# A two-layer attention and recurrence kernel: the merge's tokens and left weights loaded during the last block-sparse sample

## The chip, the cores and the metric

The program runs on one core of a Trainium2 chip, in one launch. The metric is the device time of one execution in microseconds; the time given for a kernel is the median of several runs.

## What is computed

Two layers over one prompt of 512 tokens and eight samples of 8 new tokens each, model width 1024, all in float32. The first layer projects its input with `w_in_ab` to queries, keys, values and gates, attends in several ways (dilated windows; compressed, selected and windowed blocks against paged caches), and merges. The merge is the part that the change is mostly about:

```python
def ab_merge(o_a, o_cmp, o_slc, o_win, ga, gb, gl, w_out, dtype):
    g = jax.nn.sigmoid(gl).reshape(B, T, 3, H_KV_B, R_B, 1)
    o_b = g[:, :, 0] * o_cmp + g[:, :, 1] * o_slc + g[:, :, 2] * o_win
    h = jnp.concatenate([o_a.reshape(B, T, -1) * jax.nn.silu(ga), o_b.reshape(B, T, -1) * jax.nn.silu(gb)], axis=-1)
    return jnp.einsum('bte,ed->btd', h.astype(dtype), w_out)
```

`h` has 2048 columns, `w_out` is 2048 by 1024. The output is added to the scaled input and normalized; the second layer (a gated recurrence over 16 heads, with its own projections) follows. Both layers also return states: rows of caches shifted by 8 and the new rows behind them.

## The kernel before, in words

The program is a row of blocks, each with a hand-written instruction list per engine and semaphores between them; all engines meet at a block's end. `build` (L3275) sets them up: `turn_tokens` transposes the input, `project_ab` projects it, `attend_prompt` and `attend_and_compress` follow, `attend_sample_b` does the block-sparse attention of the samples, `merge` the output projection and norm, `recurrence` and `project_out` the second layer. Nearly all loads are issued by SP, in the order written, on one queue.

**Start.** `turn_tokens` (L106) loads the identity, five row tiles of x, the weights of the first unit of `project_ab` in one DMA (`ahead`), and five small loads of the page table. TensorE transposes the tiles in groups of four, VectorE copies each group out of PSUM (L149, ten copies), and at the end computes `page_idx` from the page table (L153). In `project_ab` (L175) TensorE first makes the samples' rows of unit 0 (L380) and then products by blocks (L389 and L395, a Strassen-like scheme); GpSimd makes sums of the weights (L598) and VectorE sums of the tokens (L562) for them.

**The last samples.** `attend_sample_b` (L1812) handles samples 0 to 7, two in flight. Keys and values lie in two sets of buffers in turn: the even samples' in `late`, a buffer of 4 MB, the odd samples' in two of the three arenas. SP's list (L1889 on): for each sample the loads of its window, then the store of the results of the sample two before (`store`, L1899); then `ahead`, which loads the first quarter of the prompt's merged heads from DRAM (`scratch_h`, 4 of 16 tiles of 128 by 512) and as much of the left half of `w_out` into the third arena; then the stores of samples 6 and 7. TensorE makes six of the merge's matmuls with these at the end (L975).

**The merge.** `merge` (L979) computes the prompt's 512 by 2048 times 2048 by 1024 product by one level of a Strassen-Winograd scheme: tokens in two halves of 256, heads in an early and a late half of 8 tiles, columns in LEFT and RIGHT. It has seven products of 16 matmuls each (A is tokens, B is weights): P1 = A11 B11, C11 = A12 B21 added to it, P5 = S1 T1, C12, P6, P7 and P4. S1 to S4 are sums of token blocks, T1 to T4 of weight blocks, all made by VectorE. A 128x512 matmul in float32 shows as two records of PE in the trace. T1 = B12 - B11 is written over B11 and T2 over it again:

```python
        T1, T2, T3, T4 = B11, B11, B12, B21
```

so T1 has to wait until `acc_s`, the product of the samples' 64 rows, which reads B11, is done (`ys_done`). Those 64 rows are not in `scratch_h`: the block reads six inputs of 64 by 1024 and the small `gl` back from DRAM (L1057, L1058) after the stores of the last samples have landed (`rows_stored`). ScalarE's list is in this order:

```python
                act.wait_ge(in_ready, 16 * 7)
                nc.scalar.activation(sig[:, :, :], ins[:, 0:2, :], ACT.Sigmoid).then_inc(sig_ready, 1)
                nc.scalar.activation(sgl[:, :, :], gl[:, :, :], ACT.Sigmoid).then_inc(sig_ready, 1)
                for t in range(2):
                    act.wait_ge(p1_done, t + 1)
                    nc.scalar.copy(first[t], acc_a[t][:, :]).then_inc(first_copied, 1)
```

The `first` copies (L1091) keep P1, which C11 then adds to in the same banks, so C11 waits for them. VectorE gates and adds the branches of the samples' rows (L1147 to L1153), GpSimd does the other half (L1120); both wait for the sigmoids. Then VectorE makes S1, S3, S2, S4 (L1128, L1129) and T1 (L1133). TensorE's order (L1254 on) is P1, C11, the transposes of the samples' rows (L1274), their product (L1282), P5, C12, the turn of the normalized sample rows, P6, P7, turns, P4, turns. SP's order (L1051 on): rest of the upper left weights, tokens of heads 4 to 7, then the inputs of the samples, tokens of heads 8 to 15, lower left weights (two loads of 64 partitions), upper right, lower right (two of 64), x, constants, the constants of the recurrence, and two early pairs of cache rows (8 MB each, DRAM to DRAM, L3390). The output tokens transposed go to `x1T`, which the recurrence reads.

## Time and profile before

| | |
|---|---|
| median of 3 runs | 1973.15 us (1972.31 to 1977.8) |
| profiled execution | 1970.12 us, span 1968.3 us |
| mean granted TensorE clock | 0.977 |
| TensorE busy | 1853.9 us (94%) |
| VectorE busy | 1148.2 us (58%) |
| ScalarE busy | 773.4 us (39%) |
| GpSimd busy | 391.0 us (20%) |
| DMA | 443.35 MB, mean 225 GB/s |

The profiled execution's own time is 1.8 us above its span and 3.0 us below the median of the runs. TensorE carries the program; the other engines' shares are averages over stages in which each is at times what TensorE waits for. Times in the views count from the span's start: `turn_tokens` ends at about 16, `attend_sample_b` at about 1116, `merge` at about 1263. PE is TensorE's matmuls, PEld its weight loads, DVE VectorE, ACT ScalarE, POOL GpSimd, SPq the DMA issues of SyncE. PEclk 1.00 is TensorE's 2.4 GHz, 0.50 its 1.2 GHz.

### The profile page before, as it was taken

Reading aid. Unit: us, or ns where it says so; the run is one execution under the profiler, and the core shown is the slowest. Engines: PE = TensorE matmul, PEld = TensorE weight load, DVE = VectorE, ACT = ScalarE, POOL = GpSimd, SP = SyncE. Lnnn points to the kernel's source line nnn. Section 1 sums busy time; section 2 is a strip of 40 time slices with the busy share of each in tenths; the row PEclk is TensorE's granted clock in tenths of the full one; section 3 lists DMA queues with packets and bytes.
Section 4 is the critical chain, followed back from the end, with each engine's and each line's share of the span. In section 5 each row is a group of like instructions: output and inputs, shape, how many; then the busy total and the mean of one; then the engine's idle time right before and its main releaser. Section 6 shows DMA issues by size and latency. Waiting matters only on the chain. (4 is left out here: it accounts for less than half of the span.)

```text
span 1968.3 us, 45788 instructions
## 1 busy us (share of the span) xinstructions
PE 1853.9 (94%) x18642; PEld 1390.3 (71%) x18642; DVE 1148.2 (58%) x2781; ACT 773.4 (39%) x1641; POOL 391.0 (20%) x424
## 2 busy tenths in 40 slices
PE   7999999999997999999889869999999999999998
PEld 7988888876776777777466524577777777777533
DVE  3111131147884444442776247589889898898565
ACT  0000011148883443443376410135455555564500
POOL 5442333335770000000545010000000000000000
PEclk9999999999998999999799989999999999999999
DMA  7243322436248999996565599699999999994231
GB/s 185 82 155 90 81 79 69 79 78 175 65 172 246 411 385 370 385 376 268 202 244 199 180 273 327 186 325 307 344 341 309 349 330 306 336 326 139 73 117 43
DMA packets 223663, 443.35 MB, mean 225 GB/s; under 512 B 60352, under 2 KB 181712, under 8 KB 206816
## 3 DMA queue, kind: packets, MB, share of 16 engines
q1 hardware_dynamic: 216000, 364.57, 57.4%
q0 software_dynamic: 7456, 75.86, 10.5%
q8 instruction: 150, 2.46, 0.5%
q14 instruction: 57, 0.47, 0.1%
HBM read 413.70 MB, written 165.23 MB: 294 GB/s over the span
## 5 line engine op out<-in xcount | busy, mean ns | idle before, releaser
L2502 PE MATMUL three<-x1T,arena 128*128 128x288 f32 x768 | 202.1, 410 | 1.4 <-PEq L1049 0.9
L2502 PEld LDWEIGHTS three<-x1T,arena 128*128 128x128 f32 x768 | 145.8, 192 | 41.2 <-issue 1.1
L2825 POOL TENSOR_TENSOR rec_v_own<-rec_sV,row_own 64x512 f32<-64x512 f32 x16 | 23.5, 1469 | 679.4 <-ACT rec_sV L2757 679.4
L598 POOL TENSOR_TENSOR late<-late 128x512 f32<-128x512 f32 (+2 forms) x76 | 111.8, 1471 | 211.6 <-PE pab_bZ L380 120.8
L1653 DVE COPY sa_kT<-sa_bT 128x512 f32<-128x512 f32 x80 | 55.2, 689 | 91.8 <-PE sa_bT L1509 91.7
L879 ACT ACTIVATE ap_sc<-ap_sc,ap_nmax 128x256 f32<-128x256 f32 (+1 forms) x192 | 106.3, 556 | 4.3 <-DVE ap_nmax L903 4.2
L903 DVE CUSTOM_DVE_ANT_0 ap_sc<-ap_bS,ap_bias 128x256 f32<-128x256 f32 (+1 forms) x192 | 86.0, 485 | 15.4 <-DMA ap_bias<-in_bias_p 8.8
L1653 ACT COPY sa_kT<-sa_bT 128x512 f32<-128x512 f32 x80 | 46.9, 586 | 93.9 <-PE sa_bT L1509 93.7
L938 POOL TENSOR_SCALAR ap_sc<-ap_sc,ap_rden,sgl 128x256 f32<-128x256 f32 (+3 forms) x128 | 76.4, 606 | 29.7 <-DVE ap_rden L911 29.7
L1672 DVE COPY sa_xT<-sa_bT 128x512 f32<-128x512 f32 x64 | 43.8, 684 | 65.8 <-PE sa_bT L1574 65.5
L465 ACT COPY zs<-pab_bZ 128x128 f32<-128x128 f32 (+2 forms) x22 | 6.4, 290 | 174.5 <-PE pab_bZ L380 174.5
L2502 PE MATMUL three<-x,arena 128*128 128x288 f32 x256 | 69.5, 415 | 0.6 <-DVE rec_qq L2927 0.6
L1588 PE MATMUL sa_bH<-sa_xT,late 64*128 64x128 f32 x1024 | 66.0, 277 | 4.0 <-issue 3.6
L1588 PE MATMUL sa_bH<-sa_xT,sa_w1v 64*128 64x128 f32 x1024 | 65.3, 276 | 1.5 <-issue 0.8
L1509 PE MATMUL sa_bT<-ident,arena 64*128 64x64 f32 x1280 | 57.6, 229 | 9.6 <-ACT sa_pT_new L1664 2.5
L1588 PEld LDWEIGHTS sa_bH<-sa_xT,late 64*128 64x128 f32 x1024 | 60.5, 188 | 8.4 <-issue 7.9
L2502 PEld LDWEIGHTS three<-x,arena 128*128 128x128 f32 x256 | 47.8, 192 | 24.6 <-issue 12.4
L1509 PEld LDWEIGHTS sa_bT<-ident,arena 64*128 64x128 f32 x1280 | 51.3, 143 | 18.6 <-issue 16.7
L1588 PEld LDWEIGHTS sa_bH<-sa_xT,sa_w1v 64*128 64x128 f32 x1024 | 60.3, 188 | 5.6 <-issue 5.0
L389 PE MATMUL pab_bA<-xT,late 128*128 128x256 f32 x256 | 62.1, 386 | 0.0
L2932 DVE RECIPROCAL rec_sf<-rec_sf 128x576 f32<-128x576 f32 x16 | 60.0, 3753 | 0.6
L1672 ACT COPY sa_xT<-sa_bT 128x512 f32<-128x512 f32 x64 | 37.7, 588 | 51.6 <-PE sa_bT L1574 51.3
(593 smaller groups left out, 4503.1 us busy)
## 6 DMA issues: line engine op xcount, KB each, us to landing
out<-in_cache_a_k SPq DMA_DIRECT2D x8, 8160.0 KB, 29.0
out<-in_cache_a_v SPq DMA_DIRECT2D x8, 8160.0 KB, 29.2
arena<-in_cache_a_k SPq DMA_DIRECT2D x40, 1024.0 KB, 9.2
arena<-in_cache_a_v SPq DMA_DIRECT2D x40, 1024.0 KB, 9.5
arena<-in_w_in_c SPq DMA_DIRECT2D x64, 512.0 KB, 7.0
late<-in_w_in_ab SPq DMA_DIRECT2D x128, 64.0 KB, 2.3
late<-in_w_in_ab SPq DMA_DIRECT2D x8, 1024.0 KB, 5.2
ap_bias<-in_bias_p SPq DMA_DIRECT2D x16, 512.0 KB, 3.9
```

The source lines that it names most:

```text
L389: last = nc.tensor.matmul(bank[:, 0:HALF], left[:, k, 0:n], right[:, k, :], start=(first and k == 0), stop=(k == 3), skip_group_check=True)
L598: nc.gpsimd.tensor_tensor(to, a, b, op).then_inc(sums, 1)
L879: nc.scalar.activation(at, at, ACT.Exp, bias=nmax[:, i % RING, h:h + 1], scale=-1.0, accum_out=den[:, i % RING, h:h + 1]).then_inc(exp_don ...
L903: nc.vector.tensor_tensor_reduce(out=sc[i % RING][h][:, 0:cols], in0=bS[i % 2][h][:, 0:cols], in1=bias[grp % 2][:, h, SEQ - cols:SEQ], sca ...
L938: nc.gpsimd.tensor_scalar(at, at, rden[:, i % RING, h:h + 1], gate, ALU.mult, ALU.mult).then_inc(p_ready, 1)
L1509: last = nc.tensor.transpose(pair[half][:, n * HD:(n + 1) * HD], ring[at % RING][r, t, j * P:(j + 1) * P], ident[r, r])
L1588: last = nc.tensor.matmul(bH[g][:, 0:P], w1[i % 2][r, EACH * f + j, :], xT[r, n % QUARTERS, j, :], start=(f == 0 and j == 0), stop=(f == Q ...
L1653: copy(to, bT[n % 2][half][:, :].rearrange("p (j t k) -> p j t k", j=4, t=2)).then_inc(copied[half], 1)
L1672: copy(xT[:, n % QUARTERS, :, HD * half:HD * half + HD], bT[m % 2][half][:, :].rearrange("p (c n) -> p c n", n=HD)).then_inc(copied[half], 1)
L2502: last = nc.tensor.matmul(grouped(bank[:, 0:NT_HALF]), left[:, k, :], right[:, k, :, :], start=(first and k == 0), stop=(k == 3), skip_gro ...
L2825: nc.gpsimd.tensor_tensor(v_own[:, :, :], sV[0:TS, :].unsqueeze(1).broadcast_to([TS, HALF_NB, P]), row_own[:, :].unsqueeze(2).broadcast_to ...
L2932: line(nc.vector.reciprocal(sf[:, :], sf[:, :]))
```

## The change

- `turn_tokens`: the copies of the transposed tiles are split, the lower half on VectorE and the upper on ScalarE. The page table's loads and `page_idx` move to `project_ab` (behind the loads of unit 1 on SP; on VectorE into unit 1). The first unit's weights come in four loads, and the first product waits for them one by one.
- `late` is no buffer of its own any more but the first 4 MB of `oT`, the home of the recurrence's outputs, which so is set aside from the start.
- `attend_sample_b`: behind the store of sample 6 SP waits until seven of the eight samples are through with their values (`o_done`), and loads the rest of the upper left weights and the tokens of heads 4 to 15 into `late` (`load_merge_late`); then, when the last sample's keys are turned, the lower left weights into an arena in eight loads of 128 partitions (`load_merge_lower`). The store of sample 7 comes behind them.
- `merge`: those loads are gone from its list; the lower right weights too come in eight loads of 128 partitions. VectorE makes S1 and S3 ahead of the samples' rows. T1 gets a place of its own in `x1T`; the wait for `ys_done` moves from T1 to T2, and ScalarE waits for T2 before it writes `x1T`.

```diff
--- before.py
+++ after.py
@@ turn_tokens
-        turn_done, copied, ident_ready, pages_ready = (s.sem(n) for n in ("turn_done", "copied", "ident_ready", "pages_ready"))
+        turn_done, ident_ready = s.sem("turn_done"), s.sem("ident_ready")
+        copied = [s.sem(f"copied{half}") for half in range(2)]
...
-                for to, what in page_loads:
-                    sp.dma_start(to, what, allow_slow_non_contiguous=True).then_inc(pages_ready, 16)
...
-                        if t >= 4:
-                            pe.wait_ge(copied, t - 3)
+                        if m >= 2:
+                            pe.wait_ge(copied[half], m - 1)
...
-                    for half in range(2):
-                        t = 2 * m + half
-                        dve.wait_ge(turn_done, t + 1)
-                        nc.vector.tensor_copy(xT[:, 4 * half:4 * half + 4, m * P:m * P + n],
-                                              turned[t % 4][:, :, 0:n]).then_inc(copied, 1)
-                idx, pages, per, rest = page_rows
-                dve.wait_ge(pages_ready, 16 * len(page_loads))
-                nc.vector.tensor_scalar(idx[:, :], pages[:, :], float(per), rest[:, 0:1], ALU.mult, ALU.add).then_inc(copied, 1)
-                dve.wait_ge(copied, 2 * len(rows) + 1)
-
-
+                    dve.wait_ge(turn_done, 2 * m + 1)
+                    nc.vector.tensor_copy(xT[:, 0:4, m * P:m * P + n], turned[2 * m % 4][:, :, 0:n]).then_inc(copied[0], 1)
+                dve.wait_ge(copied[0], len(rows))
+
+            @block.scalar
+            def _(act):
+                for m, r in enumerate(rows):
+                    n = r.shape[0]
+                    act.wait_ge(turn_done, 2 * m + 2)
+                    nc.scalar.copy(xT[:, 4:8, m * P:m * P + n], turned[(2 * m + 1) % 4][:, :, 0:n]).then_inc(copied[1], 1)
+                act.wait_ge(copied[1], len(rows))
...
@@ project_ab
+            if u == 0:
+                for piece in first_pieces:
+                    engine.wait_ge(piece, 16)
...
                 load(1)
+                for to, what in page_loads:
+                    sp.dma_start(to, what, allow_slow_non_contiguous=True).then_inc(pages_ready, 16)
                 s.clear_last(sp)
...
+                        if u == 0:
+                            pe.wait_ge((first_pieces + [main_in])[k * FIRST_PIECES // KD], 16)
...
+                    if (u, i) == (1, 2):
+                        row, pages, per, rest = page_rows
+                        dve.wait_ge(pages_ready, 16 * len(page_loads))
+                        line(nc.vector.tensor_scalar(row[:, :], pages[:, :], float(per), rest[:, 0:1], ALU.mult, ALU.add))
...
@@ beside merge
+def merge_late(h, w_rows, late):
+
+    left, tokens = merge_late_places(late)
+    return [(left, w_rows[MERGE_AHEAD * P:MERGE_HALF * P, 0:512].rearrange("(k p) c -> p k c", p=P)),
+            (tokens[:, 0:4, :], h[4:8].rearrange("k p t -> p k t")), (tokens[:, 4:12, :], h[8:16].rearrange("k p t -> p k t"))]
+
+
+def merge_lower_rows(w_rows, k, c):
+
+    return w_rows[1024:2048, c].rearrange("(g k p) c -> k g p c", g=KVB, p=HD)[k]
+
+
+def merge_late_places(late):
+
+    n = (MERGE_HALF - MERGE_AHEAD) * 512
+    return late[:, 0:n].rearrange("p (k c) -> p k c", c=512), late[:, n:n + (16 - MERGE_AHEAD) * SEQ].rearrange("p (k t) -> p k t", t=SEQ)
...
@@ merge
-        left_rest, right_upper = s.sb("left", [P, HALF_K - AHEAD, 512]), s.sb("right", [P, HALF_K, 512])
+        left_rest, tokens_rest = merge_late_places(late)
+        right_upper = s.sb("right", [P, HALF_K, 512])
         left_lower, right_lower = (a[:, :].rearrange("p (k c) -> p k c", k=HALF_K) for a in arena[1:3])
-        tokens_rest = s.sb("hT", [P, 16 - AHEAD, SEQ])
...
-        T1, T2, T3, T4 = B11, B11, B12, B21
+        T1_home = x1T[:, :, :].rearrange("p k t -> p (k t)")[:, 0:HALF_K * 512].rearrange("p (k c) -> p k c", c=512)
+        T1, T2, T3, T4 = [T1_home[:, k, :] for k in range(HALF_K)], B11, B12, B21
...
-                sp.dma_start(left_rest[:, :, :], w_rows[AHEAD * P:HALF_K * P, LEFT].rearrange("(k p) c -> p k c", p=P)).then_inc(left_in[0], 16)
-                sp.dma_start(tokens_rest[:, 0:4, :], h[4:8].rearrange("k p t -> p k t")).then_inc(tokens_in[0], 16)
                 rows_stored(sp)
...
-                sp.dma_start(tokens_rest[:, 4:12, :], h[8:16].rearrange("k p t -> p k t")).then_inc(tokens_in[1], 16)
-                for g in range(KVB):
-                    sp.dma_start(left_lower[HD * g:HD * g + HD, :, :], lower_rows(g, LEFT)).then_inc(left_in[1], 16)
-                sp.dma_start(right_upper[:, :, :], w_rows[0:HALF_K * P, RIGHT].rearrange("(k p) c -> p k c", p=P)).then_inc(right_in[0], 16)
-                for g in range(KVB):
-                    sp.dma_start(right_lower[HD * g:HD * g + HD, :, :], lower_rows(g, RIGHT)).then_inc(right_in[1], 16)
+                sp.dma_start(right_upper[:, :, :], w_rows[0:HALF_K * P, RIGHT].rearrange("(k p) c -> p k c", p=P)).then_inc(right_upper_in, 16)
+                for k in range(HALF_K):
+                    sp.dma_start(right_lower[:, k, :], merge_lower_rows(w_rows, k, RIGHT)).then_inc(right_lower_in, 16)
...
                 norm.scalar(act, 0, n)
+                act.wait_ge(t2_ready, 1)
                 turn_in(0)
...
+                a11, a12, a21, a22 = fours(0, 0), fours(1, 0), fours(0, 1), fours(1, 1)
+                s1 = [S1[:, 0:4, :], S1[:, 4:8, :]]
+                dve.wait_ge(ahead_in, 32)
+                dve.wait_ge(tokens_first_in, 16)
+                dve.wait_ge(tokens_last_in, 16)
+                token_sum(s1, a21, a22, ALU.add).then_inc(s1_ready, 1)
+                dve.wait_ge(s1_ready, 1)
+                token_sum(a21, a11, a21, ALU.subtract).then_inc(s3_ready, 1)
+                dve.wait_ge(s3_ready, 1)
 
                 dve.wait_ge(sig_ready, 2)
...
-                a11, a12, a21, a22 = fours(0, 0), fours(1, 0), fours(0, 1), fours(1, 1)
-                s1 = [S1[:, 0:4, :], S1[:, 4:8, :]]
-                dve.wait_ge(ahead_in, 32)
-                dve.wait_ge(tokens_in[0], 16)
-                dve.wait_ge(tokens_in[1], 16)
-                token_sum(s1, a21, a22, ALU.add).then_inc(s1_ready, 1)
-                dve.wait_ge(s1_ready, 1)
-                token_sum(a21, a11, a21, ALU.subtract).then_inc(s3_ready, 1)
-                dve.wait_ge(s3_ready, 1)
                 dve.wait_ge(p1_done, 2)
                 token_sum(a11, s1, a11, ALU.subtract).then_inc(s2_ready, 1)
                 dve.wait_ge(s2_ready, 1)
                 dve.wait_ge(c11_done, 2)
                 token_sum(a12, a12, a11, ALU.subtract).then_inc(s4_ready, 1)
-                dve.wait_ge(left_in[0], 16)
-                dve.wait_ge(right_in[0], 16)
-                dve.wait_ge(ys_done, 1)
+                dve.wait_ge(left_rest_in, 16)
+                dve.wait_ge(right_upper_in, 16)
                 weight_sum(T1, B12, B11).then_inc(t1_ready, 1)
...
                 dve.wait_ge(t1_ready, 1)
-                dve.wait_ge(right_in[1], 32)
+                dve.wait_ge(right_lower_in, 16 * HALF_K)
+                dve.wait_ge(ys_done, 1)
                 weight_sum(T2, B22, T1).then_inc(t2_ready, 1)
...
-                dve.wait_ge(left_in[1], 32)
+                dve.wait_ge(left_lower_in, 16 * HALF_K)
...
-                pe.wait_ge(left_in[0], 16)
-                pe.wait_ge(tokens_in[0], 16)
+                pe.wait_ge(left_rest_in, 16)
+                pe.wait_ge(tokens_first_in, 16)
...
-                pe.wait_ge(tokens_in[1], 16)
-                pe.wait_ge(left_in[1], 32)
+                pe.wait_ge(tokens_last_in, 16)
+                pe.wait_ge(left_lower_in, 16 * HALF_K)
...
@@ attend_sample_b
                 ahead(sp)
-                for b in (NB - 2, NB - 1):
-                    store(b)
+                store(NB - 2)
+                sp.wait_ge(o_done, NB - 1)
+                ahead_late(sp)
+                wait_turns(sp, "K", NB - 1, QUARTERS - 1)
+                ahead_lower(sp)
+                store(NB - 1)
...
@@ build
+        oT = keep(top, "oT", [P, HC, TOK])
         with ExitStack() as until_merge:
-            late = keep(until_merge, "late", [P, 8 * D_MODEL])
+            late = oT[:, :, :].rearrange("p h t -> p (h t)")[:, 0:8 * D_MODEL]
...
-                    first_unit = [(to, what, w_first_in) for to, what in
-                                  ab_loads(d["w_in_ab"], AB_UNITS[0], main[:, 0:4096].rearrange("p (k c) -> p k c", k=KD))]
-                    turn_tokens(nc, x_rows, xT, ident, d["ident"], page_loads, (idx, pages, per, rest), first_unit)
-                    n_moved, move_rows, all_moved, all_published, z_stored = project_ab(nc, xT, main, w_first_in, d["w_in_ab"], d["z"], qT, hT, kv, kv_b, sgl, cmp_weights, pe_bias, pTc, vd, zs,
-                                        ident, d, moved)
+                    first_unit = [(to[:, 2 * k:2 * k + 2], what[:, 2 * k:2 * k + 2], w_first_in[k]) for to, what in
+                                  ab_loads(d["w_in_ab"], AB_UNITS[0], main[:, 0:4096].rearrange("p (k c) -> p k c", k=KD)) for k in range(FIRST_PIECES)]
+                    turn_tokens(nc, x_rows, xT, ident, d["ident"], first_unit)
...
+                def load_merge_late(sp):
+                    for (to, what), arrived in zip(merge_late(d["h"], w_out_ab, late), merge_late_in):
+                        sp.dma_start(to, what).then_inc(arrived, 16)
+
+                def load_merge_lower(sp):
+                    to = arena[1][:, :].rearrange("p (k c) -> p k c", c=512)
+                    for k in range(MERGE_HALF):
+                        sp.dma_start(to[:, k, :], merge_lower_rows(w_out_ab, k, slice(0, 512))).then_inc(merge_late_in[3], 16)
...
-        oT = keep(top, "oT", [P, HC, TOK])
```

SP's list at the end of `attend_sample_b` and the start of `merge`. Before (names beginning with mab_ and arena are buffers of the merge, sb_ob a sample's results, scratch_h the prompt's merged heads in DRAM, in_w_out_ab the weights):

```order
L3365 DMA arena<-scratch_h 128x4x512
L1899 DMA scratch_ocmp<-sb_ob 16x8x64
L1899 DMA scratch_owin<-sb_ob 16x8x64
L1052 DMA mab_left<-in_w_out_ab 128x4x512
L1053 DMA mab_hT<-scratch_h 128x4x512
L1057 DMA mab_ins<-scratch_z 64x1024 x2
L1058 DMA mab_gl<-scratch_z 64x48
L1059 DMA mab_hT<-scratch_h 128x8x512
L1061 DMA arena<-in_w_out_ab 64x8x512 x2
L1062 DMA mab_right<-in_w_out_ab 128x8x512
L1064 DMA arena<-in_w_out_ab 64x8x512 x2
```

And after the change:

```order
L3400 DMA arena<-scratch_h 128x4x512
L1928 DMA scratch_owin<-sb_ob 16x8x64
L3407 DMA oT<-in_w_out_ab 128x4x512
L3407 DMA oT<-scratch_h 128x4x512
L3407 DMA oT<-scratch_h 128x8x512
L3412 DMA arena<-in_w_out_ab 128x1x512 x8
L1928 DMA scratch_ocmp<-sb_ob 16x8x64
L1087 DMA mab_ins<-scratch_z 64x1024 x2
L1088 DMA mab_gl<-scratch_z 64x48
L1089 DMA mab_right<-in_w_out_ab 128x8x512
L1091 DMA arena<-in_w_out_ab 128x1x512 x8
```

Eleven loads (three and eight) now stand ahead of the stores of the last sample, and nothing but the samples' inputs ahead of the right weights in the merge.

VectorE's list at the start of `merge`, before (w_out_rows holds S1, mab_sig and mab_ins are the samples' rows):

```order
L1147 TENSOR_TENSOR mab_sig<-mab_sig,mab_ins 64x1024
L1150 TENSOR_TENSOR mab_ins<-mab_ins,mab_sgl 64x1024 x3
L1153 TENSOR_TENSOR mab_ins<-mab_ins,mab_sig 64x2x8x64
L1128 TENSOR_TENSOR w_out_rows<-arena,mab_hT 128x1024
L1129 TENSOR_TENSOR w_out_rows<-mab_hT 128x1024
L1128 TENSOR_TENSOR arena<-arena 128x4x256
L1133 TENSOR_TENSOR arena<-mab_right,arena 128x512 x4
L1133 TENSOR_TENSOR mab_left<-mab_right,mab_left 128x512 x4
```

And after the change:

```order
L1156 TENSOR_TENSOR w_out_rows<-arena,oT 128x1024
L1157 TENSOR_TENSOR w_out_rows<-oT 128x1024
L1156 TENSOR_TENSOR arena<-arena 128x4x256
L1185 TENSOR_TENSOR mab_sig<-mab_sig,mab_ins 64x1024
L1191 TENSOR_TENSOR mab_ins<-mab_ins,mab_sig 64x2x8x64
L1156 TENSOR_TENSOR arena<-w_out_rows,arena 128x4x256
L1161 TENSOR_TENSOR x1T<-mab_right,arena 128x512 x4
L1161 TENSOR_TENSOR x1T<-mab_right,oT 128x512 x4
```

The four sums of S1 and S3 now stand ahead of the samples' rows, and T1 goes to x1T instead of over its operand.

## Rows read from the trace of the kernel before

**Rows 1.** Windows: busy us of each engine, granted clock, DMA share, GB/s.

```profile
1104.00:1113.00 9.00, 9.00 (x200) 6.95 (x200) 2.37 (x9) 4.91 (x14) 0.00 (x0) 1.00 0.01 2
1300.00:1400.00 100.00, 100.00 (x785) 78.16 (x784) 88.77 (x178) 50.69 (x77) 4.70 (x3) 1.00 1.01 328
```

**Rows 2.** Waits from 1104 to 1240: total us, times, longest.

```profile
PE begun L1233 <- DMA arena<-in_w_out_ab: 12.9, 1, 12.9
PE mab_acc_b L1233 <- DVE mab_left L1133: 5.2, 1, 5.2
```

**Rows 3.** Timeline of PE in the merge: start, us, instructions [idle before].

```profile
1116.31 1.96 PE L1255 MATMUL begun<-arena 128*128 128x512 f32 x4 [0.30 <-PEq L1884]
1124.59 9.75 PE L1233 MATMUL begun<-mab_left,mab_hT 128*128 128x512 f32 x16 [6.32 <-DMA mab_hT<-scratch_h]
1147.26 15.53 PE L1233 MATMUL begun<-arena,mab_hT 128*128 128x512 f32 x32 [12.93 <-DMA arena<-in_w_out_ab]
...
1183.70 5.78 PE L1233 MATMUL mab_acc_b<-arena,w_out_rows 128*128 128x512 f32 x8 [5.19 <-DVE mab_left L1133]
...
1199.62 13.90 PE L1233 MATMUL mab_acc_b<-arena,mab_hT 128*128 128x512 f32 x32
```

**Rows 4.** Timeline of ACT and DVE in the merge.

```profile
1132.30 1.91 ACT L1087 ACTIVATE mab_sig<-mab_ins 64x2048 f32<-64x2048 f32 x1 [14.74 <-DMA mab_gl<-scratch_z]
1134.25 1.04 ACT L1091 COPY w_out_rows<-begun 128x512 f32<-128x512 f32 x2
1134.37 1.22 DVE L1147 TENSOR_TENSOR mab_sig<-mab_sig,mab_ins 64x1024 f32<-64x1024 f32 x1 [20.67 <-ACT mab_sgl L1088]
...
1147.07 1.21 DVE L1128 TENSOR_TENSOR w_out_rows<-arena,mab_hT 128x1024 f32<-128x1024 f32 x1
...
1178.65 2.50 DVE L1133 TENSOR_TENSOR arena<-mab_right,arena 128x512 f32<-128x512 f32 x4 [13.39 <-PE begun L1282]
```

**Rows 5.** Timeline of SP's DMA issues.

```profile
1102.01 0.60 SPq L1899 DMA_DIRECT2D scratch_owin<-sb_ob  x1
...
1121.23 0.60 SPq L1058 DMA_DIRECT2D mab_gl<-scratch_z  x1
...
1122.53 7.41 SPq L1061 DMA_DIRECT2D arena<-in_w_out_ab  x2
```

**Rows 6.** DMA issues from 1070 to 1200: KB each, median us to landing.

```profile
scratch_oslc<-sb_ob SPq DMA_DIRECT2D x3, 32.0 KB, 1.9
...
mab_gl<-scratch_z SPq DMA_DIRECT2D x1, 12.0 KB, 11.0
```

**Rows 7.** Windows while mab_ins, tokens of heads 8-15, lower left weights moved.

```profile
1125.00:1132.00 7.00, 7.00 (x11) 2.74 (x11) 0.00 (x0) 0.00 (x0) 0.00 (x0) 0.65 1.03 219
1133.00:1137.00 4.00, 1.34 (x4) 0.27 (x2) 2.59 (x2) 2.29 (x4) 2.58 (x1) 0.97 1.06 387
1138.00:1146.00 8.00, 0.00 (x0) 0.00 (x0) 7.83 (x6) 0.00 (x0) 3.06 (x1) 0.50 1.06 217
```

**Rows 8.** The start: timelines of DVE, POOL, PE, SP, and two landings.

```profile
15.99 0.23 DVE L153 TENSOR_SCALAR page_idx<-pages,place_in_page 128x8 int32<-128x8 int32 x1 [2.89 <-DMA place_in_page<-in_block_of_page]
...
16.83 11.47 POOL L598 TENSOR_TENSOR late<-late 128x816 f32<-128x816 f32 x4 [16.39 <-POOLq L115]
...
35.21 1.95 POOL L598 TENSOR_TENSOR gT<-arena 128x816 f32<-128x816 f32 x1
...
28.45 3.00 PE L395 MATMUL pab_bC<-late,xT 128*128 128x204 f32 x16 [1.13 <-POOL late L598]
...
3.07 0.77 SPq L120 DMA_DIRECT2D t_x<-in_x_sample  x1
3.88 0.59 SPq L122 DMA_DIRECT2D late<-in_w_in_ab  x1
...
late<-in_w_in_ab SPq DMA_DIRECT2D x1, 1632.0 KB, 11.1
t_x<-in_x_sample SPq DMA_DIRECT2D x1, 256.0 KB, 7.6
```

31 lines of the change are left out of this document (18 added, 13 removed).

## The prediction

> **What bounds the kernel now.** I read the waits of the stretch around the merge first, then the engines' timelines there, then the transfers, and last the start of the program.
>
> TensorE is full for most of the program: in a stretch of the recurrence it is busy 100 of 100 us at the full clock, 2.4 GHz, although the DMA engines are full too [rows 1]. So time can be saved only where TensorE stands still, and the merge is the densest such place. It stands still three times: 6.3 us for the second quarter of the tokens (heads 4 to 7) [rows 3], 12.9 us for the lower left weights and 5.2 us for the difference T1 [rows 2]. All the while before them, from 1104 to 1113, the DMA engines moved nothing [rows 1]: the loads of the merge are issued only when the last sample is over, at 1116.3 [rows 3].
>
> In the chain of products of the merge [rows 3], the first product (P1) runs from 1124.59, the second (C11) from 1147.26 for 15.53 us, the sample rows and their product follow, then P5 from 1183.70 to 1199.62, then C12 for 13.90 us. C12 has 32 records like C11 and P5 and is the only one that runs at the full clock throughout, so 13.9 us is what 32 such records cost without a wait. P1 has 16 and took 9.75 where half of C12 is 6.9; each of the others lost about 2 us to the 1.2 GHz level after a standstill.
>
> **A bound that hides behind.** With the loads moved, the next thing C11 waits for is not a DMA of its own. It starts only when ScalarE has copied P1 out, and ScalarE does that after its two sigmoids, which wait for the seven small inputs (mab_ins, mab_gl): they begin at 1132.30, the copies at 1134.25 [rows 4]. These inputs are read back from DRAM after the last sample's results have been stored, and the change can't move them ahead. So their landing sets the new start.
>
> **The loads.** The change issues 1+1+2 MB behind the store of sample 6, whose last issue began at 1102.01 [rows 5], and 2 MB of lower left weights in eight pieces behind them, all ahead of the store of sample 7. Loads into 128 partitions move 387 GB/s, those into 64 partitions 217 (the lower weights of before) to 219 (mab_ins) [rows 7]. The new pieces fill 128 partitions, so I take 387 for all 6.29 MB: 16.3 us. With first data some 1.9 us after the issue at 1102.6 (what a lone small store takes to land [rows 6]), the four loads land by about 1120.8. Does the SP queue get through its issues? In the merge it was held up, 7.41 us for two issues [rows 5], with 5.8 MB issued and, by the rate, under 2 MB of them moved: about 4 MB outstanding. Here 4.2 MB are out at 1104.5 and the pieces follow as data land, by about 1110, ahead of the last store, which comes some 2 us before the stage begins. So I cost the issues at nothing: the last sample's products cover them. The store of sample 7 does pay. Its 96 KB stand behind the loads and land near 1122, not at about 1117.
>
> The inputs wait for that store. Before, the last was issued at 1121.23 [rows 5] and landed 11.0 us later [rows 6], at 1132.2, after queueing behind 2 MB; their 1.57 MB took 7.8 us from the moment the tokens had landed (1124.6). Now the queue ahead of them is empty: 1122 + 1.9 + 7.8 gives 1131.7. That is only 0.6 us sooner than 1132.3. Bounds: 1127, if the loads go at the best rate and the store lands at once, and 1136, if the issues hold SP back.
>
> **The merge, term by term.**
> 1. P1 needs nothing more once the stage begins. It runs at the full clock behind the four leftover records [rows 3], from 1118.3 to 1125.2. Its two waits are gone, but C11 doesn't start at its end.
> 2. C11 starts at 1131.7 + 1.95 (sigmoids, 1132.30 to 1134.25) + 0.5 (first copy) = 1134.1 against 1147.26: **13.1 us** gained. The two sigmoid results also start VectorE's chain (1134.37 to 1147.07, 12.7 us [rows 4]), now 1133.7 to 1146.4. TensorE needs its end when C11 is over. I leave C11 at 15.5 us, since it again follows a standstill (of 9 us, at which the clock fell before); bounds 13.9 and 17.4. It ends at 1149.6, so 3.2 us cover the chain.
> 3. The first four token sums (S1, S3) move ahead of that chain on VectorE, 4 times 1.2 us [rows 4], into the time in which it waits for the sigmoids: nothing. S2 and S4 stay behind the chain.
> 4. T1 is written to a place of its own, so it needn't wait for the sample product, which reads the weights it overwrote. Its eight differences take 5.0 us (four took 2.50) [rows 4], after S4 of 2.4 us: 1149.6 + 7.4 = 1157.0. The sample product ends 15.8 us after C11 as before (1162.79 to 1178.6), at 1165.4. T1 is ready 8.4 us ahead of it; the upper right weights it needs land by about 1137. **5.2 us** gained.
> 5. Without that standstill P5 takes 13.9 rather than 15.9 us: **2.0 us**.
> 6. C12, P6, P7, P4 and the norms keep their distances: T2 now waits for the sample product, which is over some 20 us earlier; the added wait on ScalarE (x1T is T1's home until T2 is made) stands ahead of the copies of the sample rows, behind C12. T2 is ready about 9 us before C12 ends. Nothing.
> The loads behind (upper right, lower right in eight pieces, x) end about 20 us earlier as well, since 6.3 MB left the stretch and the lower halves go at the whole rate instead of half. So the 16 MB of cache rows behind them keep their distance to the recurrence's weights. Sum of the merge: 20.3.
>
> **The start of the program.** TensorE's third product there (28.45) follows at once on GpSimd's four weight sums, 11.47 us from 16.83 [rows 8]. They start when the first block ends, and that ends with page_idx, which waited until 15.99 for a load. The change takes that off and splits the ten copies between VectorE and ScalarE, so the block would end near 12, when the last rows of x, issued at 3.07 and landed 7.6 us later, are turned. But the sums need the whole first weights, issued at 3.88 and landed 11.1 us later, at 15.0 [rows 8], whether in one load or four. So 1.8 us of start. The four sums took 2.87 us each; the same operation later takes 1.95 [rows 8]. VectorE's sums, which ran beside them, now start nearly 3 us before. Between no change and 3.7 us I take 1.8. Against it stands TensorE: it does its first product while the pieces land, then waits for GpSimd, so some of the 1.2 GHz level may fall on records that count now. None to 3 us; 0.6 taken. **3.0 us** gained (bounds 5.5 gained, 1.2 lost). The page loads go behind the second weights on SP, and their row on VectorE is one short instruction in a stretch where it waits: nothing.
>
> The eight and four pieces are a choice that could cost. The trace: the six inputs of 256 KB, issued back to back at 0.6 us each up to 1121.23 [rows 5], took with the small seventh 7.8 us, which is their bytes by the rate and little more, so queued pieces overlap [rows 6, 7]. The Trainium skill, "SBUF — State Buffer", section "The DMA setup-cost knee", reckons about 2 us per transfer besides its bytes and advises the largest single transfer. Applied to each queued piece, that would put eight times 2 us on the lower weights and leave almost nothing of the gain; the row speaks against reading it so.
>
> **Sum.** 20.3 + 3.0 = 23.3 us. The profiled execution took 1970.12 us (span 1968.3), so 1946.8 by its own measure. The median of the runs shown is 3.0 us above it, and the forecast is for such a median: 1949.8.
>
> **The rivals.**
> - *The inputs land sooner.* If the store isn't held up by the loads, they land at 1127, and C11 starts 4.7 us earlier; the chain on VectorE then ends at 1141.7, still in time. 1945. For it: the store is under 2% of the bytes, and a lone one lands in 1.9 us. Against it: it is issued last, on the same queue.
> - *The early loads go at half rate or hold SP.* 217 GB/s for 6.29 MB is 29 us: landed at 1133.5, store at 1135, inputs at 1144.5, C11 at 1147. Term 2 is gone, terms 4 and 5 stay with the start: 10.2 us, 1963. Against it: the halved rate goes with 64 partitions in both rows.
> - *Each piece costs what a lone transfer does,* 1.9 us [rows 6]: 15 us on the lower weights and so on the inputs, C11 at 1149, and some 6 us lost at the start by the first weights. -1.9+7.2-5.8: 1973.6. That is the skill's rule above read to the letter.
> - *The change doesn't do what it says:* the wait ahead of the new loads (seven of eight samples' products done) is met only near the last sample's end. All lands 11 us later: C11 at 1145, 12 us gained in all, 1961.
> - *Given back.* The gain dwindles in the recurrence, whose DMA share is 1.01 [rows 1]. Any amount; about 1962. Against it: TensorE isn't seen to wait for a load there.
> - *Slower.* The same place, further: the cache rows now meet the weight loads of the heads at another phase, and each of 16 heads waits for its weights. It decides from 1.5 us a head (24 us); at 3 us it is 48, so 1998. Against it: the stretch starts with the same distances.
>
> **How the numbers follow.** Forecast 0.66; sooner 0.11; half rate 0.10; pieces 0.03; late wait 0.03; given back 0.05; slower 0.02. The likeliest case alone spans 1943.5 to 1955, by the bounds of the inputs' landing, C11 and the start; to hold 8 in 10 with part of the half rate, the range is 1943.5 to 1961. A run of this kernel can tell 0.3% (5.9 us) from no change. Faster by more: 0.66 + 0.11 + 0.10 + 0.03 + 0.03 of what is given back = 0.93. Same: the pieces and the rest, 0.05. Slower 0.02.
>
> **What would show it.** In the profile after: P1 starting with no wait for a DMA and 16 records in 6.9 us; an idle stretch of about 9 us ahead of C11 put down to ScalarE, whose sigmoids start near 1128.7 in that profile's time (3 us earlier start); no idle ahead of P5, and T1's differences ahead of the end of the sample product; DMA engines full from 1101 on; TensorE's third product near 25.5. It is wrong if C11 starts sooner than ScalarE's copy allows in this order, if the store of sample 7 lands before the loads, if P5 still waits, or if the distance from the merge's end to the program's end has changed by more than 2 us.

## The result, and the profile after

The changed kernel took **2008.85 us**, the median of 4 runs (2004.85 to 2013.89), against 1975.47 of the kernel before (4 runs, 1972.31 to 1980.8): a ratio of 1.0167 (1.0133 to 1.0202). It is slower by some 33 us where 1949.8 was forecast. The profiled execution took 2004.85 us with a span of 2003.1, 34.8 us longer than the span before.

First the page's strips in 40 slices, the busy share of TensorE and VectorE, TensorE's granted clock and the DMA engines:

```profile
span 2003.1 us, 45804 instructions
...
PE   8999999989988999998998358999999999999998
...
DVE  3211131158874444434766144588989889888565
...
PEclk9999999999998999998999688999999999999999
DMA  6333323354259999997565239799999999995131
```

A hole stands in TensorE's row at slices 23 and 24 (1102 to 1202 us), and the DMA row reads 2 and 3 right there. That is the thing to ask about in a stage that waits for loads: TensorE stands still and the DMA engines look idle too. The windows of that stretch (columns as in [rows 1]) say more:

```profile
1098.00:1109.00 11.00, 10.72 (x205) 7.66 (x205) 2.60 (x10) 4.79 (x14) 0.00 (x0) 1.00 1.01 361
1112.00:1136.00 24.00, 0.00 (x0) 0.00 (x0) 0.00 (x0) 0.00 (x0) 0.00 (x0) 0.52 0.13 51
...
1170.00:1200.00 30.00, 18.42 (x72) 7.89 (x70) 16.48 (x18) 1.20 (x4) 0.00 (x0) 0.86 0.14 52
```

Up to 1109 the early loads go as forecast, 361 GB/s with all 16 DMA engines busy. Then, for 24 us, no compute engine does anything and the DMA engines move 51 GB/s at a share of 0.13, which is 2/16 = 0.125. The third row has the same share and rate. What moves there is told by SP's timeline (start, us, issues):

```profile
1096.14 0.60 SPq L1928 DMA_DIRECT2D scratch_owin<-sb_ob  x1
1096.78 0.59 SPq L3407 DMA_DIRECT2D oT<-in_w_out_ab  x1
1097.41 1.06 SPq L3407 DMA_DIRECT2D oT<-scratch_h  x2
1098.58 39.39 SPq L3412 DMA_DIRECT2D arena<-in_w_out_ab  x8
1138.01 4.99 SPq L1928 DMA_DIRECT2D scratch_ocmp<-sb_ob  x1
...
1143.68 0.60 SPq L1928 DMA_DIRECT2D scratch_owin<-sb_ob  x1
1151.96 1.13 SPq L1087 DMA_DIRECT2D mab_ins<-scratch_z  x2
...
1156.96 35.12 SPq L1091 DMA_DIRECT2D arena<-in_w_out_ab  x8
```

The three early loads are issued in 1.7 us. The eight pieces of the lower left weights (L3412) then hold SP's queue for 39.39 us, 4.9 us each, and behind them stand the three stores of sample 7, the last of which ends the block. The eight pieces of the lower right weights (L1091) do the same for 35.12 us. TensorE pays at both places (timeline, columns as in [rows 3]):

```profile
1108.45 1.98 PE L1008 MATMUL begun<-arena 128*128 128x512 f32 x4 [0.28 <-issue]
1144.97 3.75 PE L1284 MATMUL begun<-arena 128*128 128x512 f32 x4 [34.54 <-PEq L1913]
1148.52 8.10 PE L1262 MATMUL begun<-oT 128*128 128x512 f32 x16
1164.77 15.44 PE L1262 MATMUL begun<-arena,oT 128*128 128x512 f32 x32 [8.15 <-ACT w_out_rows L1118]
...
1211.12 9.25 PE L1311 MATMUL begun<-arena,mab_hs 128*64 128x512 f32 x32 [22.06 <-DMA arena<-in_w_out_ab]
1220.30 14.00 PE L1262 MATMUL mab_acc_b<-x1T,w_out_rows 128*128 128x512 f32 x32
1234.14 13.90 PE L1262 MATMUL mab_acc_b<-arena,oT 128*128 128x512 f32 x32
```

34.54 us at the end of the last sample's block (L1913 is that block, PEq TensorE's sequencer), with no tensor named, since TensorE waits for the other engines of the block and the last of them is SP; 8.15 ahead of C11; 22.06 in the middle of the sample product, at the lower right weights. Before, the merge's standstills were 6.3, 12.9 and 5.2 us [rows 2, 3], 24.4 in all; now 64.8. From the end of the last sample's own matmuls to the recurrence's first product it is 187.8 us now and was 147.7, so 40.1 more, close to the 40.4 by which these sums differ. The rest: the merge was reached 5.6 us earlier, and the distance from its end to the program's end is 704.9 us (704.6 before).

### The profile page after: what moved, and what is told of

Its sections match the earlier page's. It is cut to its first block and busy times, and to the rows that moved or that the text cites. A ratio compares the mean times of both kernels' runs of the same rounds, so it can differ in the third digit from the quotient of the medians.

```text
span 2003.1 us, 45804 instructions
## 1 busy us (share of the span) xinstructions
PE 1854.2 (93%) x18642; PEld 1389.0 (69%) x18642; DVE 1143.9 (57%) x2776; ACT 776.2 (39%) x1646; POOL 388.5 (19%) x424
## 5 line engine op out<-in xcount | busy, mean ns | idle before, releaser
L613 POOL TENSOR_TENSOR oT<-oT 128x512 f32<-128x512 f32 (+2 forms) x76 | 110.0, 1447 | 210.5 <-PE pab_bZ L391 121.7
L1617 PE MATMUL sa_bH<-sa_xT,oT 64*128 64x128 f32 x1024 | 66.3, 277 | 3.5 <-issue 3.2
L1617 PEld LDWEIGHTS sa_bH<-sa_xT,oT 64*128 64x128 f32 x1024 | 60.6, 188 | 8.0 <-issue 7.5
L400 PE MATMUL pab_bA<-xT,oT 128*128 128x256 f32 x256 | 62.1, 386 | 0.0
```

Of the source, the lines that this page charges most:

```text
L400: last = nc.tensor.matmul(bank[:, 0:HALF], left[:, k, 0:n], right[:, k, :], start=(first and k == 0), stop=(k == 3), skip_group_check=True)
L613: nc.gpsimd.tensor_tensor(to, a, b, op).then_inc(sums, 1)
L1617: last = nc.tensor.matmul(bH[g][:, 0:P], w1[i % 2][r, EACH * f + j, :], xT[r, n % QUARTERS, j, :], start=(f == 0 and j == 0), stop=(f == Q ...
```

## The theory and its rivals

The pieces' source is a view of the weight's rows in the order (g k p), of which piece k takes g = 0, 1 and p = 0 to 63: its outermost dimension has **two** entries. The theory (A in the expectations): such a load is shared out over two DMA engines, at 51 GB/s, and the queue holds SP until most of it is through. The Trainium skill says so, in "DMA: Bandwidth & Descriptors", section "Why a DMA increments its semaphore by 16 and not by 1": the number of engines is the largest up to 16 that divides the outermost dimension (other than 1) of both sides. The trace agrees: a share of 0.13. A share alone could also be all 16 engines busy an eighth of the time, but the times of the trace's DMA packets exclude that: from 1112 to 1136 two packets of 2048 bytes are in flight (now and then a third, as one follows another), each for 84 ns; in a full load of the kernel before (1133 to 1137) it is 16 or more, at the same median of 84 ns. So a packet isn't slower here, there are only two at a time. The prediction did not weigh this rule.

The rivals: each piece has a cost of its own (5 us here), whatever its shape; or the DRAM rows are slow to read in that order; or the early loads themselves, or the split of the start, disturb the stage. All experiments are variants of the changed kernel or of the one before, beside which they ran; ratios are to the latter.

## Experiments: the pieces undone, both and one at a time

**Both undone.** The lower weights go in two loads of 64 partitions, as before, at the places where the change issues them. All the rest of the change stays.

```diff
-                    for k in range(MERGE_HALF):
-                        sp.dma_start(to[:, k, :], merge_lower_rows(w_out_ab, k, slice(0, 512))).then_inc(merge_late_in[3], 16)
+                    for g in range(KVB):
+                        sp.dma_start(to[HD * g:HD * g + HD, :, :], merge_lower_half(w_out_ab, g, slice(0, 512))).then_inc(merge_late_in[3], 16)
```

(merge_lower_half is `w_rows[1024 + 512 * g:1536 + 512 * g, c].rearrange("(k p) c -> p k c", p=HD)`; the same edit for the right side, and 32 in place of 16 * HALF_K in the waits.)

> The changed kernel with the lower weights, left and right, each loaded by two loads of 64 partitions as before, instead of eight loads of 128 whose source has an outermost dimension of 2; all else of the change stays. Theory A (a load whose source begins with a dimension of 2 is spread over 2 DMA engines only, 50 GB/s): the 34.5 us in which all engines wait for SP at the start of the merge and the 22 us wait in the sample product go; 2 MB at 217 GB/s take 9.7 us; no windows near 50 GB/s. 1954 us, 1948 to 1962. Theory B (the pieces are innocent, the issues are held up because loads run beside the last sample): the wait at the stage's start stays over 20 us, 1990 or more.

Measured: 1953.45 us (4 runs), ratio 0.99 (0.9864 to 0.9936). So the change without its pieces is **22.5 us faster** than before by the medians, close to the 23.3 forecast for the whole; the interval of the ratio takes in 12.6 to 26.9 us. The early loads, the split start and the rest of the change are all still in this kernel, so none of them is what made the changed one slow. TensorE's timeline:

```profile
1114.12 1.96 PE L1289 MATMUL begun<-arena 128*128 128x512 f32 x4 [0.30 <-PEq L1918]
1115.91 7.03 PE L1267 MATMUL begun<-oT 128*128 128x512 f32 x16
1137.71 16.12 PE L1267 MATMUL begun<-arena,oT 128*128 128x512 f32 x32 [14.77 <-ACT w_out_rows L1123]
...
1162.49 7.07 PE L1316 MATMUL begun<-arena,mab_hs 128*64 128x512 f32 x32
1169.48 14.00 PE L1267 MATMUL mab_acc_b<-x1T,w_out_rows 128*128 128x512 f32 x32
```

P1 follows with no wait, one standstill is left ahead of C11, put down to ScalarE, and P5 follows the sample product at once. SP's timeline, where the two issues take 6.10 us instead of 39.39 and the stores follow as the results come:

```profile
1101.70 6.10 SPq L3417 DMA_DIRECT2D arena<-in_w_out_ab  x2
1110.72 0.64 SPq L1933 DMA_DIRECT2D scratch_ocmp<-sb_ob  x1
```

**Only the left undone** (eight pieces stay on the right; the edit above on its left side alone).

> The changed kernel with only the lower LEFT weights (those loaded in the last sample) by two loads of 64 partitions; the lower right ones stay in eight pieces. Theory A: the barrier wait of 34.5 us goes, the eight right pieces take 42 us at 50 GB/s and TensorE waits some 20 us in the middle of the sample product: 1976 us, 1970 to 1984. If only the position of the loads matters, the time is that of the run with both undone.

Measured: 1980.54 us (9 runs), ratio 1.0022 (1.0007 to 1.0038); a few us over the expected 1976, within its range. (The profiled execution, at 1969.8, is the fastest of the nine: it reached the merge 8.9 us earlier than that with both undone.) The wait in the sample product is still there, the one at the block's end is gone. From the list of waits:

```profile
PE begun L1316 <- DMA arena<-in_w_out_ab: 22.2, 1, 22.2
```

**Only the right undone** (the eight pieces stay on the left).

> The changed kernel with only the lower RIGHT weights by two loads of 64 partitions; the lower left ones stay in eight pieces during the last sample. Theory A: SP is held 39 us at the eight issues, the stage begins as late as in the changed kernel, but the wait of 22 us in the sample product goes: 1985 us, 1979 to 1992.

Measured: 1984.32 us (8 runs), ratio 1.0044 (1.0022 to 1.0067), where 1985 was expected. The other wait is there, and it alone:

```profile
PE begun L1289 <- PEq L1918: 35.0, 1, 35.0
```

Against both undone, the right pieces cost 27 us of the median and the left ones 31. Together that is 58, and the changed kernel is 55 above it (2008.85 against 1953.45): the two places add up. The traces say it more sharply: from the end of the last sample's matmuls to the recurrence it is 134.3 us with both undone, 158.4 with the pieces on the right alone, 165.3 with those on the left alone and 187.8 with both, so 24.1 + 31.0 against 53.5. The waits account for most: 22.2, and 35.0 less what C11 waits less behind it (8.6 us in this run, 14.77 with both undone).

## Experiments: the number of pieces against their shape

**Sixteen pieces of half the size.** If a piece costs something as such, twice as many cost twice as much; if the outermost dimension decides, pieces into 64 partitions from one block of rows (outermost 64) are fast.

```diff
                     for k in range(MERGE_HALF):
-                        sp.dma_start(to[:, k, :], merge_lower_rows(w_out_ab, k, slice(0, 512))).then_inc(merge_late_in[3], 16)
+                        for g in range(KVB):
+                            sp.dma_start(to[HD * g:HD * g + HD, k, :], merge_lower_half(w_out_ab, g, slice(0, 512))[:, k, :]).then_inc(merge_late_in[3], 16)
```

(The right side likewise.) The same bytes from the same DRAM rows to the same places, in 16 issues a side.

> The changed kernel with each of the eight pieces cut in two, sixteen loads of 64 partitions by 512 on each side, the outermost dimension of each source being 64. Theory A: as fast as the two big halves, 217 GB/s, so within 4 us of that run (1950 to 1960). Theory C (each piece costs a fixed 5 us, whatever its shape): sixteen pieces take 80 us on each side, over 2080 us. Theory D (128-partition pieces are bound by where their rows lie in DRAM): sixteen pieces read the same rows and stay near 50 GB/s, about 2009.

Measured: 1955.56 us (2 runs), ratio 0.9896 (0.9857 to 0.9935), 2.1 us above the two large loads and within the range expected. SP's timeline has all 16 through in a third of the time that 8 took:

```profile
1101.12 13.36 SPq L3419 DMA_DIRECT2D arena<-in_w_out_ab  x16
```

Neither a price of 5 us per piece nor the DRAM rows can be the cause. What differs from the changed kernel is that a piece reads one block of 64 rows, so that its source no longer begins with a dimension of two (and that it is half as large and fills 64 partitions, which in [rows 7] goes with the lower rate).

The pieces aren't free, and they don't move at the 217 of the two large loads either. The same window of this run and of that with both undone (columns as in [rows 1]), then TensorE in this run:

```profile
1113.00:1119.00 6.00, 1.90 (x3) 0.87 (x4) 1.81 (x2) 1.28 (x1) 0.00 (x0) 0.89 1.07 267
1113.00:1119.00 6.00, 5.70 (x14) 2.28 (x13) 2.49 (x3) 1.28 (x1) 0.00 (x0) 1.00 1.07 218
```

```profile
1117.10 3.17 PE L1290 MATMUL begun<-arena 128*128 128x512 f32 x4 [4.67 <-PEq L1919]
...
1135.47 17.01 PE L1268 MATMUL begun<-arena,oT 128*128 128x512 f32 x32 [7.86 <-ACT w_out_rows L1124]
```

Sixteen issues keep SP busy for 13.36 us instead of 6.10, so the stores of sample 7 go out later and TensorE waits 4.67 us at the block's end. In return the pieces, which alternate between the two halves of the partitions, move at 267 GB/s against 218, and C11 waits 7.86 us instead of 14.77. In all the stretch from the last sample's matmuls to the recurrence takes 134.2 us against 134.3. Why alternating halves move faster was not tried.

**The pieces alone, in the kernel before.** The cause should act without the rest of the change.

```diff
-                for g in range(KVB):
-                    sp.dma_start(right_lower[HD * g:HD * g + HD, :, :], lower_rows(g, RIGHT)).then_inc(right_in[1], 16)
+                for k in range(HALF_K):
+                    sp.dma_start(right_lower[:, k, :], w_rows[1024:2048, RIGHT].rearrange("(g k p) c -> k g p c", g=KVB, p=HD)[k]).then_inc(right_in[1], 16)
```

> The kernel BEFORE with one thing changed: its lower right weights, a load of the merge, come in eight loads whose source begins with a dimension of 2, instead of two loads of 64 partitions. Nothing runs beside the last sample and no block's end waits for these issues. Theory A (2 DMA engines, 50 GB/s): 2 MB take 42 us instead of 10; a window in them shows a DMA share of 0.12 to 0.14; TensorE waits some 20 us in the sample product: 1998 us, 1992 to 2006. If the held-up issues only hurt beside a block's end: within 6 us of before.

Measured: 2007.16 us (2 runs, 2003.54 to 2010.79), ratio 1.0151 (1.0111 to 1.0192): the kernel before becomes about as slow as the changed one by this edit alone. A window while the pieces move (columns as in [rows 1]), SP's issues, and the wait:

```profile
1160.00:1170.00 10.00, 10.00 (x25) 4.22 (x23) 1.25 (x2) 0.00 (x0) 0.00 (x0) 1.00 0.13 51
```

```profile
1140.62 45.03 SPq L1064 DMA_DIRECT2D arena<-in_w_out_ab  x8
```

```profile
PE begun L1282 <- DMA arena<-in_w_out_ab: 26.0, 1, 26.0
```

The same 0.13 and 51 GB/s. It is slightly beyond the range expected (1992 to 2006). The wait is 26.0 us where I had some 20, and this execution also reached the merge 7.5 us later than the kernel before, which the edit can't touch. Such a shift in the sample stage is seen in both directions between executions, and the expectations took no account of it.

## Experiments: the other parts of the change

**The start alone** (turn_tokens, the four first pieces and the page rows as the change has them; all of the merge as before).

```diff
-def turn_tokens(nc, rows, xT, ident, ident_in, page_loads, page_rows, ahead):
+def turn_tokens(nc, rows, xT, ident, ident_in, ahead):
...
+                        if u == 0:
+                            pe.wait_ge((first_pieces + [main_in])[k * FIRST_PIECES // KD], 16)
```

> The kernel before with only the change's part at the start (copies split between VectorE and ScalarE, page loads moved, first weights in four loads of 128 partitions). The merge is that of before. If the gain of some 3 us seen at TensorE's third product lasts to the end: 0.9985 of before, 1972.6 against 1975.5. If the four pieces were slow too, or the later stages swallow it: 1.000 or more.

Measured: 1969.19 us (10 runs), ratio 0.9965 (0.994 to 0.9991). A gain of 1.8 to 11.8 us, which takes in the 3.0 forecast. In this run's trace TensorE's third product starts at 24.48 against 28.45 [rows 8], 4.0 us earlier. The changed kernel's own start shows where such a gain comes from. POOL's and PE's timelines there:

```profile
15.98 9.47 POOL L613 TENSOR_TENSOR oT<-oT 128x816 f32<-128x816 f32 x4 [15.54 <-DMA oT<-in_w_in_ab]
```

```profile
13.58 3.28 PE L391 MATMUL pab_bZ<-oT,xT 128*64 128x204 f32 x32 [0.88 <-PEq L116]
...
25.59 3.00 PE L406 MATMUL pab_bC<-oT,xT 128*128 128x204 f32 x16 [1.71 <-POOL oT L613]
```

The third product starts at 25.59, 2.9 us earlier than before. It splits otherwise than I had it: the first block ends about 1 us later than the 12 I had (TensorE's first product starts at 13.58 here, but at 12.51 in the run of the start alone), the sums begin only 0.9 us earlier (15.98 against 16.83), and the four of them take 9.47 us instead of 11.47.

**T1 over its operand again**, in the kernel with both pieces undone.

```diff
-        T1, T2, T3, T4 = [T1_home[:, k, :] for k in range(HALF_K)], B11, B12, B21
+        T1, T2, T3, T4 = B11, B11, B12, B21
...
+                dve.wait_ge(ys_done, 1)
                 weight_sum(T1, B12, B11).then_inc(t1_ready, 1)
```

> The changed kernel with both lower weights in two loads of 64 partitions (as the first experiment) and T1 again written over its operand, with the wait for the sample product ahead of it. The term predicted for T1's own place is 5.2 us of standstill ahead of P5 and 2.0 us of clock: 1953.5 + 7.2 = 1960.7. If T1's place gives nothing (its wait is hidden now): 1953.5.

Measured: 1965.57 us (10 runs), ratio 0.9945 (0.9921 to 0.997). That is above the 1960.7 expected and 12 us above the kernel with both undone, or 9 by the ratios, whose intervals overlap. The trace has 7.2 of them, the wait and what the clock takes behind it:

```profile
PE mab_acc_b L1268 <- DVE oT L1166: 5.2, 1, 5.2
```

From P5's start to C12's it is 15.9 us here, and 13.8 with T1 in its own place: 5.2 + 2.1, as forecast (5.2 + 2.0). The other 5 us of the medians lie outside this part of the merge. In these two profiled executions the stretch behind the merge, where the kernels don't differ, takes 708.2 and 701.9 us; why it varies no run shows.

## Experiments: a version that beats both

**The lower left weights first.** With the pieces undone, the one standstill left is ahead of C11: its inputs land behind the stores, and the stores stand behind 6.3 MB on SP's queue. Here the two loads of the lower left weights are issued as soon as the last sample's keys have been turned, ahead of the store of sample 6.

```diff
                 ahead(sp)
+                wait_turns(sp, "K", NB - 1, QUARTERS - 1)
+                ahead_lower(sp)
                 store(NB - 2)
                 sp.wait_ge(o_done, NB - 1)
                 ahead_late(sp)
-                wait_turns(sp, "K", NB - 1, QUARTERS - 1)
-                ahead_lower(sp)
                 store(NB - 1)
```

> As the first experiment (both lower weights in two loads of 64 partitions), but the lower left weights are issued ahead of the store of sample 6, as soon as the last sample's keys are turned, in the time in which the DMA engines stand still. Then only 4.2 MB stand ahead of the store of sample 7. Theory (the inputs' landing sets C11's start, through ScalarE): the inputs land some 10 us sooner, at 1125 instead of 1135, and C11 starts near 1127.5 instead of 1137.7: 1943.5 us, 1940 to 1949. If something else holds C11: 1953.5.

Measured: 1950.4 us (6 runs), ratio 0.9865 (0.9839 to 0.9891), above the 1940 to 1949 expected. The standstill halves:

```profile
1126.27 15.95 PE L1267 MATMUL begun<-arena,oT 128*128 128x512 f32 x32 [7.67 <-ACT w_out_rows L1123]
```

From the end of the last sample's matmuls to the recurrence it takes 127.0 us against 134.3 with both undone, 7.3 less (125.2 in a second profiled execution of this kernel, below); the medians show 3 of them, which isn't more than they scatter. The mechanism is as expected and its size isn't: against the stage's first record C11 starts after 16.5 us instead of 23.6, 7.1 sooner where I had 10.

**ScalarE's copies ahead of its sigmoids** too. C11 waits for the copies of P1 alone, and the sigmoids wait for the inputs.

```diff
-                act.wait_ge(in_ready, 16 * 7)
-                nc.scalar.activation(sig[:, :, :], ins[:, 0:2, :], ACT.Sigmoid).then_inc(sig_ready, 1)
-                nc.scalar.activation(sgl[:, :, :], gl[:, :, :], ACT.Sigmoid).then_inc(sig_ready, 1)
...
+                act.wait_ge(in_ready, 16 * 7)
+                nc.scalar.activation(sig[:, :, :], ins[:, 0:2, :], ACT.Sigmoid).then_inc(sig_ready, 1)
+                nc.scalar.activation(sgl[:, :, :], gl[:, :, :], ACT.Sigmoid).then_inc(sig_ready, 1)
```

(the loop with the two copies of P1, between the two places, now comes first)

> As the run with the lower left weights issued first, and ScalarE copies P1 out ahead of its two sigmoids instead of behind them. Theory (C11 waits for those copies and for nothing else): the standstill of 7.7 us ahead of C11 goes, C11 runs at the full clock (13.9 instead of 15.9 us) and ends some 9 us sooner; then the samples' rows, ready 12.8 us after the sigmoids, are what TensorE waits for, so only about 3 to 4 us reach the end: 0.998 of the run with the lower weights first. If C11 would then wait for its weights: no change.

The kernel of the experiment before ran once more beside it:

> The kernel of the eighth experiment again, for a comparison on the same chip with the one above: 0.9865 of the kernel before, within 0.002.

Measured: copies first 1946.27 us (6 runs), ratio 0.9858 (0.983 to 0.9885); the other 1949.16 us (6 runs), ratio 0.9867 (0.984 to 0.9894), as expected. Both beat the two kernels of this study; between them the medians make 0.9985, where 0.998 was expected, and the intervals overlap. The timeline of PE with the copies first says why so little came of it:

```profile
1118.63 7.03 PE L1267 MATMUL begun<-oT 128*128 128x512 f32 x16
1125.50 13.90 PE L1267 MATMUL begun<-arena,oT 128*128 128x512 f32 x32
...
1145.80 1.11 PE L1308 MATMUL mab_acc_d<-ident,mab_ins 64*128 64x64 f32 x8 [5.77 <-DVE mab_ins L1196]
1147.47 1.09 PE L1316 MATMUL begun<-arena,mab_hs 128*64 128x512 f32 x1 [0.55 <-ACT mab_hs L1126]
```

C11 follows P1 at once, at the full clock, and so the standstill moves behind it: the sample rows now wait 5.77 us for VectorE's chain, which starts with the sigmoids (1132.8) whatever TensorE does, and the product behind it begins at 1.2 GHz (1.09 us for its first record against 0.61 before; 0.50 granted from 1145 to 1150). The stretch to the recurrence is 124.7 us against 125.2. The inputs are the bound; to gain more, they or the chain would have to come sooner.

## Why the prediction was wrong

**The step that failed** is one sentence under the loads: "The new pieces fill 128 partitions, so I take 387 for all 6.29 MB." I had two rates in [rows 7], 387 for loads into 128 partitions and 217 for loads into 64, and read the number of partitions as what decides. No load in those rows had a source that begins with a dimension of two. The pieces moved at 51 GB/s, two packets at a time, and 2 MB took some 41 us a side instead of 5.4. What I should have asked is not only where a new load writes, but how its source is walked, for there was no row for that.

**From it followed** "So I cost the issues at nothing". The idea behind it, that SP is held once a certain amount is outstanding, fits the trace, but the amount I had doesn't. With 4 MB outstanding all eight pieces (2 MB) would have been issued by the time the first three loads had landed, near 1111, at whatever rate they moved. SP was held for 39.39 us with far less outstanding (an estimate of 0.7 MB, below), the stores of sample 7 came behind it, and TensorE stood still for 34.5 us. The prediction named that place only in a rival, "the early loads go at half rate or hold SP", to which it gave 0.10 and a worst rate of 217 GB/s. The place was that rival's; its price was four times too small, because the nearest row was taken for a bound though it showed another shape. The rival that ended slower, in the recurrence, is not seen: 704.6 and 704.9 us from the merge's end to the program's. Over the traces of all runs this distance goes from 701.9 to 710.0, also where nothing but the start differs from the kernel before (703.0), so 2 us of it, the sign that the prediction named, is within what executions differ by. The chance of 0.02 for slower rested on the same untested reading.

Term by term, where the change runs without its pieces:

1. *P1 without a wait, at the full clock:* right, 7.03 us for 16 records, in the changed kernel too but for the clock after 34.5 us of standstill (8.10).
2. *C11 behind ScalarE's copies,* which wait for the inputs behind the sigmoids: right as a mechanism (14.77 us, ACT L1123), too large in size. From the stage's first record to C11 it is 23.6 us (1114.12 to 1137.71) and was 31.0 [rows 3]: **7.4 us gained where I had 13.1**. The inputs came 5.5 us later against the stage's start than I had them; 4.3 us of that is the lower left weights at half rate, 217 GB/s. C11 took 16.1 where I had 15.5.
3. *The first sums into idle time:* right; VectorE does them in the wait for the sigmoids. Behind it, though, its first sample operation took 3.41 us instead of 1.22 [rows 4], which C11 covers.
4. *T1 in its own place,* 5.2, and 5. *the clock behind it,* 2.0: right, 7.2 in the trace of the kernel that takes it back. It holds in the changed kernel too, where P5 follows at once.
6. *Nothing behind C12:* right. From C12's start to the recurrence it is 64.1 us before and in the changed kernel, 64.8 with the pieces undone.
7. *The start,* 3.0: 2.9 in the changed kernel's trace and 4.0 in that of the start alone, for partly other reasons (above).

The sum was 23.3 by the forecast and 22.5 as measured with the pieces undone. The spans of the two profiled executions are 18.3 us apart. The merge gives 13.4 of that, against 20.3 forecast (147.7 to 134.3; 7.4 + 5.2 + 2.1, less 0.6 of C11 and 0.7 behind C12), and the start 3.5. The stretch between them takes back 1.2 and that behind the merge gives 2.6, and both differ by several us between executions; no run here says by what. So the closeness is partly luck. Two readings in the sum are off by little: the inputs took 7.6 us from the tokens' landing, not 7.8 (1132.2 less 1124.6), and the sample product ended 15.7 us after C11, not 15.8. What the prediction set aside, a cost of about 2 us for each queued piece (the Trainium skill, "SBUF — State Buffer", section "The DMA setup-cost knee"), was rightly not put on each: sixteen pieces a side were within 2.1 us of two loads. What a queued piece does cost is SP's time, some 0.65 us an issue (10.36 us for the sixteen on the right).

## What to carry to other kernels

Before a load is split or reshaped, look at the outermost dimension of both its access patterns, the source's as much as the destination's: where it was 2, the transfer had two DMA engines, although it filled 128 partitions. No other small number was tried here. In a profile such a load is known by a DMA share of a small fraction (0.13) while the engines stand still; at a block's end the wait names no DMA, only PEq (34.54 us). And a load that is ahead of a store on the same queue is also a wait for that store, so a slow one costs where nothing reads it.

## What the runs showed of the hardware

- A load whose source has an outermost dimension of 2 moves 51 GB/s at a DMA share of 0.13, at three places and in two kernels; two loads of 64 partitions for the same bytes move 217 [rows 7]. Two packets are in flight at a time, each for 84 ns as in a full load with its 16. That is 25 GB/s for each of the two engines, and 16 of them would make about 400 by this estimate, near the 387 of a full load.
- Sixteen loads that alternate between the lower and the upper 64 partitions moved 267 GB/s, two that fill one half after the other 218 (1113 to 1119 in both runs).
- With two engines the queue fills early: when the eighth piece was issued (1138), the last 13 us of movement were still to come (to 1151), an estimate of 0.7 MB outstanding, 0.33 MB an engine. With all 16 it was about 4 MB by the prediction's estimate, or 0.25 MB an engine. This fits a limit that goes by engine rather than by bytes in all; it wasn't tried by itself.
- The clock fell to 1.2 GHz in the two long standstills of the changed kernel (0.52 granted from 1112 to 1136, 0.54 from 1190 to 1210) and was paid for behind it: four records took 3.75 us instead of 1.96, and the second half of the sample product 9.25 instead of 7.07.
